# W_ada's sums of two blocks moved to four later blocks, and the latents' turn moved one block later

**Trace summary.** One profiled execution on the slowest core, in us unless ns is written; L12 is line 12 of the kernel. 1 busy time (PEld: TensorE's weight loads), 2 busy tenths in 40 slices (PEclk: granted clock), 3 DMA queues, 4 the chain that ended last, 5 costly groups with the idle time before them and its releaser, 6 DMA issues.

```text
span 445.3 us, 5244 instructions; the slowest of 8 cores (419.9 to 445.3 us)
## 1 busy us (share of the span) xinstructions
PE 400.8 (90%) x1861; PEld 243.6 (55%) x1861; DVE 221.8 (50%) x502; ACT 127.2 (29%) x225; POOL 81.0 (18%) x64
## 2 busy tenths in 40 slices
PE   3378889999899995999999999989999986999994
PEld 1367778633566654667668888863433623333331
DVE  1689984352879888555657685474320022100001
ACT  4433332644454342322333223231121011011000
POOL 1123342010423342322224423000000000000000
PEclk9999999999999998788888888888888988799999
DMA  8999999499947899577779866999775799799990
GB/s 219 350 345 329 321 348 324 143 300 333 346 145 229 260 287 306 159 238 205 233 259 299 269 198 192 299 326 325 272 205 163 207 316 343 267 301 341 347 325 33
DMA packets 33580, 119.19 MB, mean 268 GB/s; under 512 B 3857, under 2 KB 4497, under 8 KB 33554
## 3 DMA queue, kind: packets, MB, share of 16 engines
q1 hardware_dynamic: 33408, 118.70, 82.9%
q10 hardware_dynamic: 146, 0.15, 0.1%
HBM read 118.58 MB, written 0.26 MB: 267 GB/s over the span
## 4 chain that ended last, share of the span: by engine, by line
PE 58%; issue 17%; DVE 17%; ACT 4%; DMA 2%; POOL 1%; SPq 0%; POOLq 0%; DVEq 0%; ACTq 0%
PE bank L850 22%; PE bank L921 14%; DVE raw L1273 5%; PE bank L882 3%; PE bank L873 3%; DMA xt<-in_xt 2%; DVE cv L1373 2%; PE bank L1027 2%; PE bank L1042 2%; DVE wlo L602 2%; ACT whi L597 2%; PE bank L839 1%; DVE xt L1344 1%; PE bank L1028 1%; PE bank L831 1%
## 5 line engine op out<-in xcount | busy, mean ns | idle before, releaser
L850 PE MATMUL bank<-h_parts,whi 128*128 128x512 f32 x320 | 107.8, 420 | 1.8 <-POOL wlo L602 1.8
L602 POOL TENSOR_TENSOR wlo<-raw,whi 128x1024 fp32r<-128x1024 f32 (+1 forms) x23 | 61.0, 2652 | 102.4 <-ACT whi L597 102.3
L850 PEld LDWEIGHTS bank<-h_parts,whi 128*128 128x128 f32 x320 | 64.1, 205 | 23.7 <-issue 9.1
L1373 DVE SCALAR_TENSOR_TENSOR cv<-bank,vec,cv 128x255 f32<-128x255 f32 (+1 forms) x144 | 58.3, 472 | 19.9 <-ACT cv L1106 19.8
L850 PE MATMUL bank<-h_parts,wlo 128*128 128x512 f32 x160 | 66.4, 415 | 0.0
L1273 DVE CUSTOM_DVE_ANT_0 raw<-raw,silu_c,vec 128x1024 f32<-128x1024 f32 x48 | 62.3, 1322 | 0.3 <-DVE xt L672 0.3
L1613 POOL TENSOR_TENSOR small<-small 128x1 f32<-128x1 f32 (+2 forms) x10 | 7.9, 793 | 204.8 <-DVE small L1322 202.3
L1322 DVE TENSOR_SCALAR small<-bank 128x1 f32<-128x1 f32 (+2 forms) x9 | 1.4, 159 | 85.1 <-PE bank L808 72.3
L921 PE MATMUL bank<-raw,h_own 128*64 128x512 f32 (+1 forms) x192 | 42.8, 579 | 0.7 <-issue 0.7
L850 PEld LDWEIGHTS bank<-h_parts,wlo 128*128 128x128 f32 x160 | 32.8, 205 | 6.8
L1113 ACT ACTIVATE cv<-cv 128x512 f32<-128x512 f32 x24 | 15.2, 632 | 59.5 <-DVE cv L1373 59.4
(11 more groups left out here) (249 smaller groups left out, 480.0 us busy)
## 6 DMA issues: line engine op xcount, KB each, us to landing
raw<-in_w SPq DMA_DIRECT2D x170, 512.0 KB, 9.2
late<-in_w SPq DMA_DIRECT2D x44, 512.0 KB, 12.7
xt<-in_xt SPq DMA_DIRECT2D x4, 512.0 KB, 8.9
silu_c<-in_w SPq DMA_DIRECT2D x3, 512.0 KB, 12.6
raw<-in_w SPq DMA_DIRECT2D x4, 352.0 KB, 15.4
con<-in_con SPq DMA_DIRECT2D x1, 576.0 KB, 16.9
x_rows<-in_xr SPq DMA_DIRECT2D x1, 256.0 KB, 16.9
out<-cv SPq DMA_DIRECT2D x2, 128.0 KB, 1.7
```

What stands on the lines that cost most here:

```text
L602: eng.tensor_tensor(wlo[:, s % RING, 0:n], tile_of(SPLITS[s])[:, 0:n], whi[:, s % RING, 0:n].bitcast(F32), ALU.subtract).then_inc(S["w_lo_ ...
L850: ins = pe.matmul(W[n % 2][:, :], wx[:, s % RING, cols], hx[:, k, :], start=k == 0 and m == 0, stop=k == KC - 1 and m == 2)
L1373: ins = dve.scalar_tensor_tensor(place[:, t0:t1], src[:, t0 - back:t1 - back], tap, place[:, t0:t1], ALU.mult, ALU.add)
```

**Timings so far.**

| what | value |
|---|---|
| median of the timed runs | 447.63 us |
| profiled execution, its own time | 447.08 us |
| its span (core 3, the slowest) | 445.3 us |
| TensorE matmul busy | 400.8 us (90%) |
| VectorE busy | 221.8 us (50%) |
| ScalarE busy | 127.2 us (29%) |
| GpSimd busy | 81.0 us (18%) |
| DMA, mean | 268 GB/s |
| granted TensorE clock, cores 0 to 5 | 0.904 to 0.912 |
| granted TensorE clock, cores 6 and 7 | 0.970 and 0.979 |

**Reference program.**

```python
mod = silu(c) @ W_ada + b_ada        # 6 * 1024 values: shift1, scale1, gate1, shift2, scale2, gate2
h   = rms_norm(x, g_pre_mix) * (1 + scale1) + shift1
q_lat, kv_lat, k_rope, z, xbc, dt_raw, gate_a, gate_b = split_cols(h @ W_in, IN_SIZES)
A   = mla_attention(q_lat, kv_lat, k_rope, ...) @ W_oA   # q = rms_norm(q_lat) @ w_uq, kv = rms_norm(kv_lat) @ w_ukv
Bo  = mamba2_mixer(z, xbc, dt_raw, ...) @ W_oB           # causal convolution over xbc, chunked scan
x   = x + gate1 * rms_norm((sigmoid(gate_a) * A + sigmoid(gate_b) * Bo) @ W_out)
x   = x + gate2 * rms_norm(relu((rms_norm(x) * (1 + scale2) + shift2) @ W_ff1) ** 2 @ W_ff2)
```

**Change tried.**

`ADA_AT` replaces the constant 2 by 0 at blocks 10 and 11 and by 3 at blocks 12, 13, 18 and 19 (B blocks). In the list `lat_t` goes from block 11, ahead of `uq_t`, to block 12, ahead of `qr_t`.

```diff
 ADA_FROM = 8
+ADA_AT = {10: 0, 11: 0, 12: 3, 13: 3, 18: 3, 19: 3}
...
-             7: [("qt",)], 9: [("kr",)], 10: [("uq",)], 11: [("lat_t",), ("uq_t",)],
-             12: [("qr_t",)], 13: [("uk",)], 14: [("kr_t",)]}
+             7: [("qt",)], 9: [("kr",)], 10: [("uq",)], 11: [("uq_t",)],
+             12: [("lat_t",), ("qr_t",)], 13: [("uk",)], 14: [("kr_t",)]}
...
-        for _ in range(2 if adas and at >= ADA_FROM else 0):
+        for _ in range(ADA_AT.get(at, 2) if adas and at >= ADA_FROM else 0):
             order += [adas.pop(0)] if adas else []
```

**Outcome.** Change in run time: +3.0%.

The changed kernel took 461.07 us (median of 13 runs, 445.95 to 478.03), the kernel before 448.05 us (10 runs, 446.94 to 457.86). The ratio of the compared runs is 1.0298, 95% interval 1.028 to 1.0316: slower by 3%.

A forecast was written before the change was run, and what follows sets the result against it. The prediction took TensorE to bound the kernel where the change acts, except for a 4.8 us stall in block 11. VectorE's gain and the latents' turn summed to -0.8 + 1.5 = +0.7 us, giving 448.0 us, range 444.0 to 450.5.

The forecast's parts named there:

- The slowest core keeps the clock that it had: Whole kernel: the forecast sum, -0.8 + 1.5 = +0.7 us, contained no term for a change of TensorE's clock.
- The wait for the bank goes and the scaling of z_rows takes over as what ends the stall: Block 11: TensorE's 4.8 us wait for a PSUM bank goes; VectorE's scaling of z_rows, beginning at 176.98 us, ends the stall.
- VectorE reaches the scaling 0.8 us sooner: Ahead of z_rows' scaling: block 11's sums remove about 3.3 us, third sums of blocks 12 and 13 return 2.5 us.
- If the splits move, the kernel gains 1 to 2 us: If block 12's split runs ahead of block 9's taps, its sums fill idle time there: 1 to 2 us gained, 446 us.
- The latents' turn costs about 1.5 us in block 12: Block 12: the turn, 1.35 us in the stall's shadow before, is paid where TensorE has no gap, perhaps 1.5 us.
- The third sums of blocks 18 and 19 fit in VectorE's idle time: Blocks 18 and 19: the added sums fit in VectorE's idle time; the forecast sum has no term for them.
- The range: Whole kernel: 444.0 to 450.5 us around 448.0; chance 0.94 within 2%, 0.03 faster and 0.03 slower by over 2%.
- the named slower case (452 us): Block 12: rope turn waits for the latents' eviction behind ScalarE, three sums delay the taps; two new 2 us stalls.

**Why the prediction was wrong.**

The prediction was 448.0 us in a range of 444.0 to 450.5; measured were 461.07 us, 13.0 us over the kernel before. Two steps failed: the sum put nothing for the granted clock of the slowest core pair, which made about 10 of the 13 us, and it took VectorE to reach the scaling of z_rows 0.8 us sooner, where it came 2.26 us later.

**The main cause of the 13 us is the granted clock in the last 65 us of the slowest core pair, and not the work the change moved.** The granted clock is what the chip allowed TensorE, as a share of 2.4 GHz; a pair of neighbouring cores goes through one or two stretches at 0.81, or none. On core 0 of the profiled run it stood at 0.81 again from 390 us nearly to the end at 459.0, where the slowest core of the kernel before ran at full clock. A pair of cores that runs this tail at granted clock 0.81 after a first stretch at 0.81 takes 11.6 us more than one that has the first alone: 456.6 against 445.0 us for the kernel before on one chip (medians of 9 and 12 pairs). In the timed runs the slowest pair of the changed kernel had, by its mean clock, both in 11 of 13 runs; the kernel before took 446.9 to 448.3 us, the time of one, in 7 of 10 and 457.2 to 457.9 us in 3. The medians of its two groups lie 9.9 us apart, and the slow group 3.7 us under the 461.3 us of the changed kernel's runs with both (median of 10, without the one of 478.03): that is about how the 13 us divide, if those 3 runs had both. With the tail's gaps filled with matmuls that nobody reads no pair of the changed kernel had a mean clock under 0.90, and it took 453.0 us where the kernel before took 458.4 on the same chip. The kernel before has this stretch too: on two further chips, where both kernels ran in turns, it had it in 15 of 28 runs and the changed one in 4 of 20, and the order turned round, +5.9 us on one chip and -5.7 us on the other. There the change did not bring it. Whether it made it likelier in the first comparison, and why 11 of 13 met 3 of 10 there, stays open.

**What the change itself costs is the rest, 2.4 to 4.2 us on a pair with a stretch at 0.81 and 12 us on one without.** Pairs are told apart by their mean clock: 0.89 or less with both stretches, 0.90 to 0.94 with one, 0.95 or more with none. Pairs with both took 459.3 us in the first comparison against 456.6 us before on another chip, 2.7 us; pairs with one took 442.5 against 438.3 and 440.5 against 438.1 us on one chip each; pairs with none 435.4 against 423.0 and 434.6 against 422.7. The slowest core mostly has a stretch, so it shows the small price. It is not one number: it depends on where the stretch begins. With the sums alone moved, pairs with a stretch took no longer than before (443.7 against 445.0 us with one, 456.0 against 456.6 with both).

Point by point:

- *The slowest core keeps the clock that it had.* The sum has no term for it, and this step failed, by the larger amount: the second stretch at 0.81 is worth some 10 us, as above.
- *The wait for the bank goes and the scaling of z_rows takes over as what ends the stall.* Right: 4.8 us of waiting for the latents' eviction became 5.9 us for the scaling.
- *VectorE reaches the scaling 0.8 us sooner: 3.3 us of sums leave, 2.5 us come.* This step failed. Counted from block 7's taps it came 2.26 us later (44.20 against 41.94 us). The direction of the count of sums was sound on these cores: with the splits of the weights put back to their old places in the list it came 0.28 us sooner (41.66 us). What this count left out is that a shorter weight stream moves the splits earlier, and that GpSimd's subtraction then lies over VectorE operations with two SBUF operands, which wait until it ends (its own row of a sum of 2.12 us beside others of 1.27 was such a case): 2.37 us for one of 0.3 us at 141 and at 154 us, 3.37 us for a sum of 1.27 us at 165 us. A split ahead of the head queries' eviction added a wait of 2.5 us. In all TensorE waited 9.6 us around blocks 10 to 12 instead of 4.8 on the slowest core. All this is for cores whose stretch at 0.81 begins behind block 11. On cores where it begins at about 113 us the same distance was 44.12 us with the change, 45.07 us with the kernel before and 47.48 us with the splits put back, where another split lay over the head queries' rotation; there the changed kernel reached the scaling 0.95 us sooner than the kernel before.
- *If the splits move, the kernel gains 1 to 2 us.* They moved, and the sign was wrong, for the same collisions.
- *The latents' turn costs about 1.5 us in block 12.* Right: with it alone moved, block 21 came 1.5 us later on cores with the first stretch (149.2 against 147.7 us, medians). Pairs without a stretch showed nothing of it in their time, 422.8 us against 423.0.
- *The third sums of blocks 18 and 19 fit in VectorE's idle time.* Only at clock 0.81. On a core at full clock TensorE waited 6.2 us for the second scaling of z_rows, at 245 us, where it waited 0.9 us before, and three of VectorE's sums ahead of it took 3.4 us each, with GpSimd's subtraction under them. That core's mean clock from 240 to 250 us was 0.66, where it was 1.00 before; waits and lost clock together make the 12 us of such pairs, and were not separated.
- *The range.* It was built from durations along one core. The profile of before showed what was needed for a wider one: cores 6 and 7 without a stretch at 0.81 took 419.9 and 423.4 us, the others 444.0 to 445.3. One stretch more or less on the slowest pair is worth over 10 us, and one profile and two runs cannot tell how often it comes. Of the two new stalls of 2 us in the named slower case (452 us) one came, 1.2 us for the latents' eviction on the slowest core and 0.2 us on another; TensorE did not wait for block 12's taps on either.

**What to carry to other kernels.**

Where a static schedule derives one engine's order from a stream, write out that derived order for both versions before costing anything: moving work away also moves what was placed by its length. Look for VectorE operations with two SBUF operands under GpSimd operations, and price each new overlap at up to GpSimd's whole length (2.1 us here, for a subtraction of 2.4). Where such an overlap falls moves with the clock. When all eight cores are dense in matmuls, read granted clock by core pair and stage first, compare only pairs with the same stretches, and take before and after in turns on one chip; one and the same kernel had medians of 440.4, 453.3 and 458.4 us on three chips, so a difference of 3% between two medians can be the clock alone.

**What the runs showed of the hardware.**

In every trace two neighbouring cores had the stretches at granted clock 0.81 together, while another pair of the same die could have none: in the profiled run of the changed kernel cores 0 and 1 had two (459.0 and 457.1 us, mean clock 0.890 and 0.887), cores 2 and 3 had none (436.3 and 430.5 us, 0.960 and 0.959). Where such a stretch ended before the kernel did, it had lasted 158 to 163 us in every trace, with waits of TensorE and stretches at 0.5 inside it in some. In the traces of the first comparison each began 4 to 7 us after the clock had come back from 0.5 (1.2 GHz) to full (2.4 GHz) behind a gap of TensorE. But cores that came back in the same way also stayed at full clock, and on two other chips stretches began after 12 to 82 us at full clock.

The Trainium skill, "TensorE: Matmul & The Clock Gate", section "Seeing it yourself", tells of a limiter that takes a whole die to 13/16 of the clock once three of its cores run dense matmuls and holds while the load lasts. The level agrees with the 0.81 of these rows. The extent and the end differ: here it took one pair of a die with the other left alone, and let go after some 160 us with the load still there (on core 0 of the changed kernel TensorE was busy for 18.19 of the 20 us behind 350 us, at full clock), and the measurement decides.

A VectorE operation with two SBUF operands that started under GpSimd's subtraction waited until it ended: 2.37 us in place of 0.32 for a scalar_tensor_tensor, 2.37 in place of 0.29 for a tensor_tensor, 3.37 in place of 1.27 for the fused multiply and sum of W_ada. The other way round the subtraction took 4.48 us in place of 2.4 where it started under two of those sums. Six taps with one operand in PSUM kept their 2.43 us.
